# Two buffers for the decode states of a linear attention, on eight cores

## The diff under test

`Sin` becomes two buffers, in rows 0 and 4 of `onT`. States 0 and 1 are loaded at the start. After the update of state b SyncE issues its store, waits for it, and loads state b + 2 into the same buffer. Row 4 held `sv` (one row of softplus values that ScalarE writes in each halo tile, for the running decay); `sv` now shares memory with `onb`, the normed outputs, and ScalarE waits for the last halo decay before it first writes `onb`. The waits of the later stages ask for the last store of each buffer.

```diff
-            Sin = orow[0].bitcast(F32).rearrange("p (h v) -> p h v", h=4)
+            Sin = [orow[n][:, 0:2048].bitcast(F32).rearrange("p (h v) -> p h v", h=4) for n in (0, 4)]
-            sv = orow[4].bitcast(F32).rearrange("p (i n) -> p i n", i=2)
+                sv = onb[:].rearrange("p i n -> p (i n)").bitcast(F32).rearrange("p (i n) -> p i n", i=2)
...
             q.dma_start(out=ind[:], in_=ind_d).then_inc(*ind_in.tick(0, 16))
+            for b in range(2):
+                q.dma_start(out=Sin[b].rearrange("p h v -> p (h v)"), in_=st_d[b]).then_inc(*sin_in[b].tick(b, 16))
             for b in range(16):
-                if b:
-                    sp.wait_ge(gss_out, b - 1)
-                q.dma_start(out=Sin.rearrange("p h v -> p (h v)"), in_=st_d[b]).then_inc(*sin_in.tick(b, 16))
                 sp.wait_ge(DONE, ("skv", b, 1))
-                q.dma_start(out=gss_o[b], in_=Sin.rearrange("p h v -> p (h v)")).then_inc(*gss_out.tick(b, 16))
+                q.dma_start(out=gss_o[b], in_=Sin[b % 2].rearrange("p h v -> p (h v)")).then_inc(*gss_out[b % 2].tick(b, 16))
+                if b + 2 < 16:
+                    sp.wait_ge(gss_out[b % 2], b)
+                    q.dma_start(out=Sin[b % 2].rearrange("p h v -> p (h v)"), in_=st_d[b + 2]).then_inc(*sin_in[b % 2].tick(b + 2, 16))
...
+                    if h == 0 and i == "s":
+                        act.wait_ge(DONE, ("um1", F0 - 2))
...
             def sample_state(b):
-                act.wait_ge(sin_in, b)
+                act.wait_ge(sin_in[b % 2], b)
                 if b:
                     act.wait_ge(sq_read, b - 1)
-                a.copy(Sib, Sin).then_inc(*sib_ok.tick(b))
+                a.copy(Sib, Sin[b % 2]).then_inc(*sib_ok.tick(b))
...
                     for e in range(2):
                         h = hp * 2 + e
-                        ins = v.scalar_tensor_tensor(Sin[:, h, :], Sin[:, h, :], seb[:, h * 16 + b:h * 16 + b + 1], PS[key][:, e * 256:(e + 1) * 256],
+                        ins = v.scalar_tensor_tensor(Sin[b % 2][:, h, :], Sin[b % 2][:, h, :], seb[:, h * 16 + b:h * 16 + b + 1], PS[key][:, e * 256:(e + 1) * 256],
                                                      op0=ALU.mult, op1=ALU.add)
```

More of the change, by code:

```diff
@@ L798, in build_program @@
         sbf_ok = sig("sbf_ok"); ssq_ok = sig("ssq_ok"); ssl_ok = sig("ssl_ok"); srs_ok = sig("srs_ok")
-        sin_in = sig("sin_in"); sib_ok = sig("sib_ok"); qmb_ok = sig("qmb_ok"); khmb_ok = sig("khmb_ok"); sq_read = sig("sq_read"); gss_out = sig("gss_out"); gsp_out = sig("gsp_out")
+        sin_in = [sig("sin_in0"), sig("sin_in1")]; sib_ok = sig("sib_ok"); qmb_ok = sig("qmb_ok"); khmb_ok = sig("khmb_ok"); sq_read = sig("sq_read"); gss_out = [sig("gss_out0"), sig("gss_out1")]; gsp_out = sig("gsp_out")
         psm_ok = sig("psm_ok"); pva_read = sig("pva_read"); rdens_ok = sig("rdens_ok")
@@ L1222, in turn_out @@
                     if t == 0:
-                        act.wait_ge(gss_out, 15); act.wait_ge(DONE, ("skv", 15, 1)); act.wait_ge(DONE, ("kvh", 1))
+                        act.wait_ge(gss_out[0], 14); act.wait_ge(gss_out[1], 15); act.wait_ge(DONE, ("skv", 15, 1)); act.wait_ge(DONE, ("kvh", 1))
                     a.copy(onT[:, :, t * 128:(t + 1) * 128], src).then_inc(*PS.done(key))
@@ L1412, in sample_state @@
             def sample_state(b):
-                dve.wait_ge(sin_in, b); dve.wait_ge(sib_ok, b); dve.wait_ge(DONE, ("ebl", "s"))
+                dve.wait_ge(sin_in[b % 2], b); dve.wait_ge(sib_ok, b); dve.wait_ge(DONE, ("ebl", "s"))
                 for hp in range(2):
@@ L1495, in over_gla @@
             e.wait_ge(FULL, ("ONT", NTL - 1)); e.wait_ge(DONE, ("ONT", NTL - 1)); e.wait_ge(DONE, ("o", NTL - 1, 1))
-            e.wait_ge(gsp_out, 0); e.wait_ge(gss_out, 15)
+            e.wait_ge(gsp_out, 0); e.wait_ge(gss_out[0], 14); e.wait_ge(gss_out[1], 15)
         gt_ok = sig("gt_ok"); gn_in = sig("gn_in")
@@ L1890, in sp_down @@
                 sp.wait_ge(y_out[j % 4], j)
-            sp.wait_ge(cv_out, "all"); sp.wait_ge(gsp_out, 0); sp.wait_ge(gss_out, 15)
+            sp.wait_ge(cv_out, "all"); sp.wait_ge(gsp_out, 0); sp.wait_ge(gss_out[0], 14); sp.wait_ge(gss_out[1], 15)
             for n in range(2):
```

## What the kernel has to compute

```python
def step(S, inp):                       # one block of tokens; S is (B, H, 128, 256) float32
    qb, kb, vb, gb = inp
    b = jnp.cumsum(gb, axis=2)          # log decays
    A = jnp.einsum('bhtk,bhsk,bhtsk->bhts', qb, kb, jnp.exp(rel))
    o = jnp.einsum('bhtk,bhkv->bhtv', qb * jnp.exp(b), S) + jnp.einsum('bhts,bhsv->bhtv', A, vb)
    b_last = b[:, :, -1, :]
    S = jnp.exp(b_last)[..., None] * S + jnp.einsum(
        'bhsk,bhsv->bhkv', kb * jnp.exp(b_last[:, :, None, :] - b), vb)
    return S, o
# prompts start from zeros; the samples from state_gla (128, 4, 128, 256)
```

## Baseline

| | |
|---|---|
| time, median of 3 runs | 2308.51 us (2305.79 to 2445.55) |
| the profiled execution's own time | 2305.46 us |
| its span (core 6, the slowest of 8) | 2304.4 us |
| spans of the cores | 2278.9 to 2304.4 us |
| TensorE busy, share of the span | 88% |
| VectorE / ScalarE busy | 58% / 40% |
| chain that ended last: TensorE / transfers | 66% / 10% |
| of that chain: store `gss<-sb_onT` / load `sb_onT<-st` | 3% / 2% |
| mean granted TensorE clock, core 6 | 0.953 |

### Its profile

One profiled execution on the slowest core, in us unless ns is written; L12 is line 12 of the kernel. 1 busy time (PEld: TensorE's weight loads), 2 busy tenths in 40 slices (PEclk: granted clock), 3 DMA queues, 4 the chain that ended last, 5 costly groups with the idle time before them and its releaser, 6 DMA issues.

```text
span 2304.4 us, 45760 instructions; the slowest of 8 cores (2278.9 to 2304.4 us)
## 1 busy us (share of the span) xinstructions
PE 2018.3 (88%) x16675; PEld 1106.4 (48%) x16675; DVE 1344.0 (58%) x2492; ACT 922.5 (40%) x1686; POOL 223.3 (10%) x238
## 2 busy tenths in 40 slices
PE   4888888788688988899999899997599999889995
PEld 2555566555344444455666444443244444334442
DVE  2566578677454445455676333338666666457775
ACT  1234233233343443445676322213355555334443
POOL 1000000000100000000000000004300000023332
PEclk9999899899799999999999899999899999989998
DMA  8655732430787877877574441104533222442221
GB/s 143 121 121 107 144 79 54 90 79 2 122 137 141 164 140 137 167 156 127 105 143 73 94 90 33 33 1 155 167 65 57 37 38 37 83 117 69 78 78 38
DMA packets 70189, 220.26 MB, mean 96 GB/s; under 512 B 8658, under 2 KB 32082, under 8 KB 60628
## 3 DMA queue, kind: packets, MB, share of 16 engines
q0 software_dynamic: 34160, 137.75, 36.2%
q1 hardware_dynamic: 35812, 79.61, 10.0%
HBM read 315.36 MB, written 39.70 MB: 154 GB/s over the span
## 4 chain that ended last, share of the span: by engine, by line
PE 66%; DVE 11%; DMA 10%; issue 7%; ACT 5%; DVEq 0%; POOL 0%; ACTq 0%; SPq 0%; POOLq 0%
PE ps L1759 14%; PE ps L933 11%; PE ps L1536 9%; PE ps L1907 6%; PE ps L507 4%; PE ps L500 4%; PE ps L1938 3%; DMA gss<-sb_onT 3%; PE ps L1524 3%; DVE sb_rtmp L695 2%; DMA sb_onT<-st 2%; ACT sb_P L645 2%; DVE sb_rtmp L696 2%; DMA sb_smp<-pt 2%; PE ps L518 1%
## 5 line engine op out<-in xcount | busy, mean ns | idle before, releaser
L1759 PE MATMUL ps<-sb_xT,sb_r 128*128 128x512 bf16 x1408 | 308.7, 380 | 0.0
L500 PE MATMUL ps<-sb_xa,sb_aw 128*128 128x256 bf16 (+1 forms) x2048 | 227.4, 269 | 33.7 <-DMA sb_xa<-xa 23.9
L933 PE MATMUL ps<-sb_r,sb_xT 128*128 128x512 bf16 x1008 | 238.1, 388 | 4.2 <-DVE sb_khat L1374 4.2
L500 PEld LDWEIGHTS ps<-sb_xa,sb_aw 128*128 128x128 bf16 x2048 | 188.0, 99 | 69.9 <-issue 41.4
L1759 PEld LDWEIGHTS ps<-sb_xT,sb_r 128*128 128x128 bf16 x1408 | 137.2, 98 | 161.8 <-issue 1.6
L507 PE MATMUL ps<-sb_aw,sb_xa 128*128 128x512 bf16 x576 | 138.5, 384 | 25.9 <-DVE sb_rtmp L696 25.8
L933 PEld LDWEIGHTS ps<-sb_r,sb_xT 128*128 128x128 bf16 x1008 | 99.5, 100 | 123.8 <-issue 19.2
L695 DVE TENSOR_TENSOR sb_rtmp<-ps,sb_tab 128x512 f32<-128x512 f32 (+1 forms) x128 | 83.6, 653 | 97.5 <-PE ps L500 76.6
L1345 DVE CAST sb_vb<-ps 128x512 bf16<-128x512 f32 x64 | 44.3, 692 | 162.8 <-PE ps L933 162.8
L1825 DVE SCALAR_TENSOR_TENSOR sb_cacc<-sb_attnT,sb_cw,sb_cacc 128x512 f32<-128x512 f32 x88 | 66.2, 752 | 104.6 <-ACT sb_cacc L1796 104.6
L1536 PE MATMUL ps<-sb_xT,sb_wm 128*128 128x512 bf16 x512 | 120.9, 379 | 0.0
(11 more groups left out here) (289 smaller groups left out, 3586.5 us busy)
## 6 DMA issues: line engine op xcount, KB each, us to landing
sb_xT<-xg POOLq DMA_DIRECT2D x16, 1024.0 KB, 16.9
sb_kvKA<-ka POOLq DMA_DIRECT2D x16, 1024.0 KB, 10.6
sb_kvVA<-va POOLq DMA_DIRECT2D x16, 1024.0 KB, 16.7
sb_r<-wu POOLq DMA_DIRECT2D x22, 512.0 KB, 5.2
sb_xa<-xa POOLq DMA_DIRECT2D x8, 1280.0 KB, 12.4
sb_kvKB<-kb POOLq DMA_DIRECT2D x16, 640.0 KB, 20.3
sb_kvVB<-vb POOLq DMA_DIRECT2D x16, 640.0 KB, 23.8
sb_aw<-wdil POOLq DMA_DIRECT2D x9, 1024.0 KB, 26.2
```

The costliest lines, as they stand in the source:

```text
L500: ins = t_.matmul(ps[:, a * 256:a * 256 + n], w[0][:, k, (2 * qd + a) * 128:(2 * qd + a + 1) * 128], src(k), start=k == 0, stop=k == 7)
L933: ins = t_.matmul(ps[:, 0:512], x_of(i, k), w(k), start=k == 0, stop=k == 7)
L1759: ins = t_.matmul(ps[:, 0:n], wu[:, f % 2, k, col:col + 128], xcols(k, c)[:, 0:n], start=k == 0, stop=k == 7)
```

## On the chip

Faster: a run takes 1.3% less time than it did.

The changed kernel takes 2277.0 us (2274.2 to 2279.8) against 2307.2 us: a ratio of 0.9865, 95% interval [0.983, 0.9899], that is some 30 us, 1.35% by the ratio. In three of the changed kernel's six executions, the profiled one among them, the cores of one die ran at a lower granted clock and took longer (2438.8 to 2498.4 us), as also happens to the kernel before; the 2277.0 us and the ratio are of the others, and the rows after are of cores 4 to 7 (in the table of stages also of 2 and 3, whose clock was 0.99 there).

What follows compares the result with a forecast made beforehand. TensorE was taken to bound the halo tiles of the linear attention, busy 94 of 102 us where nothing holds it up. From core 6: 2308.5 - 27.6 (wait) - 8 (clock) + 3 (give-back) = 2276 us, range 2260 to 2291.

Steps and rivals of the forecast that it cites:

- The wait: Halo tiles, core 6: TensorE's 5 waits before its product with the state all go, 27.6 us less.
- The clock: Halo windows with waits: without idle stretches TensorE is granted full clock, an estimated 8 us less for all of them.
- The give-back: Halo transfers: the same bytes in less time, cache loads behind may land later; some 3 us taken back.
- The slowest core: Whole kernel: other cores gain less but have shorter spans, so core 6 probably still sets the time, 2276 us.
- The rival: Halo: denser transfers make nine cache loads 5 us late each, 45 us, time 2321 us; slower by over 2%: chance 0.02.

## Review

### Why the prediction came true, and where a step of it missed

**The main cause.** The kernel became some 30 us faster (0.9865 [0.983, 0.9899]) because the load of a sample's state is now issued a whole state earlier, so that TensorE no longer stands before its product with the state. All of this lies in the halo, the 47 tiles of the linear attention that only build the prompt's state and in which the samples' states are handled. Before, the state's one buffer made the store of the old state (10 to 15 us on the chain of core 6) and the load of the new one (4 to 12 us) follow each other in the two or three tiles between two states, and TensorE waited 15.5 to 27.6 us per core. After, that wait is gone on all cores. With both buffers kept and only the loads put back to their old place, behind the store of the state before, the kernel took 2303.6 us, a ratio of 0.9996 [0.9985, 1.0007] to the kernel before: the gain is the time of issue, and nothing of it beyond this interval is due to the second buffer as such or to the rows that were moved.

**The wait (predicted: 27.6 us less on core 6, the slowest of the profiled execution).** Right in size and place: core 6 has no such wait any more. The sum can be followed to its end on core 5, whose matmul records are as good as complete in both traces. Its two waits that changed, for the cast state and for VectorE's decayed keys, before (us, times, longest):

```profile
PE ps L1033 <- ACT sb_onT L1238: 23.9, 5, 6.2
...
PE ps L933 <- DVE sb_khat L1374: 4.3, 8, 1.0
```

After, the first is gone and the second longer:

```profile
PE ps L935 <- DVE sb_khat L1378: 6.3, 13, 1.0
```

The halo of core 5 fell from 430.9 to 399.6 us, 31.3 us less. The wait for the state gave 23.9 us, the clock 9.2 us, and 2.0 us came back with the decayed keys, which makes 31.1.

**The clock (predicted: 8 us, an estimate from the windows).** Near: 9.2 us, measured on core 5, where the same matmuls took 384.8 us at a granted clock of 0.96 before and 375.6 us at 0.99 after. One wait of core 5 before shows where it was lost (start us, us, line, count, idle before):

```profile
722.77 1.01 PE L1033 MATMUL ps<-sb_onT 128*128 128x256 bf16 x4 [6.21 <-ACT sb_onT L1238]
...
724.86 4.99 PE L933 MATMUL ps<-sb_r,sb_xT 128*128 128x512 bf16 x16
```

After the change the same two steps of core 5:

```profile
711.60 0.61 PE L1035 MATMUL ps<-sb_onT 128*128 128x256 bf16 x4
...
713.05 3.61 PE L935 MATMUL ps<-sb_r,sb_xT 128*128 128x512 bf16 x16 [0.18 <-DVE sb_khat L1378]
```

After 6.2 us of idleness the four products took 1.01 us instead of 0.61 and the next projection 4.99 instead of 3.61. The granted clock over these two stretches was 0.50 and 0.72 before and 1.00 in both after: TensorE ran the products at 1.2 GHz, the lower of its two levels, and was granted 2.4 GHz again within the projection. That the idleness is the cause, and not the transfers, was shown by one run of the kernel before with 100 matmuls that nobody reads put into five of these waits: the clock over the halo rose from between 0.95 and 0.97 to between 0.98 and 0.99, the matmuls other than the added ones fell to 374.2 us on core 5, and the kernel took 2292.5 us instead of some 2303, although it did more. The Trainium skill, page "TensorE: Matmul & The Clock Gate", section "HAM oscillation — how this bites in real kernels", describes such a wait for a transfer after which the next group of matmuls starts at the lower clock. The traces agree, with 1.01 against 0.61 us.

**The give-back (predicted: 3 us, as the same transfers come in less time and cache loads land later).** The size was near, the reason missed in the halo. What came back there is a wait of TensorE for VectorE's decayed keys: 4.3 us in 8 times on core 5 before, 6.3 us in 13 after. The five further times are as many as the waits for a state that core 5 lost. With the loads only one state ahead, one to five waits for a state were left per core, and with the waits for decayed keys they again came to 13 on seven of the eight cores (1 and 12 on core 1, 5 and 8 on core 7). That a wait for the state had hidden one for the keys is argued from these counts; no run isolates it. Behind the halo the reason holds in part: cores 2, 4 and 7 now wait 1.6 to 4.1 us for cache loads there, against at most 0.9 us on any core before, and the tiles behind the halo of core 7 took 228.2 us against 223.7. The loads of the states do not hold these cache loads up: with 14 of the 16 state loads left out the kernel took 2277.3 us (0.9883 [0.9864, 0.9902]), and TensorE still waited for cache loads, 2.5 us in two times on core 0. What makes them late stays open.

**The slowest core (predicted: core 6 probably still sets the time, since it was slowest before).** This step missed. The lengths of the halo differed between cores by 17 us before, 417.6 to 434.3 us, because the waits differed; after, they lie within 1.5 us of each other, 398.4 to 399.9. Of cores 4 to 7 core 7 has the longest span now, 2275.3 us, and core 6 has 2270.4. Nor was core 6 a fixed slowest core before: in ten executions of the kernel before it was the slowest once, and core 5 five times. That the sum came within 1 us of the measured time is partly luck. It took off 32.6 us (27.6 + 8 - 3), and core 6 gained 34.0 us of span, but the time of the kernel, which another core set, fell by 30.2; the sum started from 2308.5 us, 1.3 us above the 2307.2 of all executions, which makes up for half of the difference.

**The rival (predicted as the strongest way to a slower kernel: denser transfers make nine cache loads in the halo 5 us late each, 2321 us).** It did not happen. The DMA engines' busy share over the halo rose from 0.76 to 0.84 on core 5, but TensorE waited for no cache load in the halo of cores 4 to 7, and behind it 1.6 us at most at a time.

**How much lead is needed** had not been asked. With the load one state ahead, issued beside the store, the kernel took 2279.8 us (0.9893 [0.9871, 0.9916]), with waits of 1.7 to 10.2 us left per core. Beside a store and the cache loads a load took 15.9 to 21.3 us on core 7's chain, and the gap between two states does not always cover that. The lead of two states covers it everywhere: no such wait is left. In time the two cannot be told apart, as their intervals overlap. The Trainium skill, page "Trainium Kernel Development and Optimization", section "Key Constraints", says that transfers issued from different engines' queues run on the same 16 DMA engines and interleave. The trace of the kernel before agrees: on core 6 a load of 0.5 MB on SyncE's queue, with its store already landed, took 4.2 us where the transfers of GpSimd's queue held 46% of the engines' time, and 11.3 us where they held 87%; the other three of its chain took 8.2 to 12.1 us at 70 to 83%.

### What to carry to other kernels

A buffer that is loaded, updated in place and stored back needs store plus load inside the gap between two uses. Compare that sum, under the stage's real traffic, with the gap, and where it is longer, issue the load at least one use earlier; here one use left waits of 1.7 to 10.2 us and two left none. Price an idle stretch of TensorE at more than its length: here 23.9 us of waits in five pieces cost 9.2 us more in clock, to be read from the busy time of the same matmuls in both traces. Where cores wait by different amounts, forecast the slowest core from the stage without its waits, as the order of the cores need not survive.

### What the runs showed of the hardware that was not expected

- Work that nobody reads made the kernel faster: 100 matmuls of 128x512, 22.4 us of TensorE's time, put into waits for a transfer, took some 11 us off the time (one run).
- Two transfers of 0.5 MB side by side, under the traffic of the cache loads, finish only a few microseconds sooner than one after the other: 15.9 to 21.3 us for five loads issued beside a store on core 7, against 16.3 to 24.9 us for six pairs of store and load on core 6.
